# A two-layer decoder step: gated linear attention as one pipeline of 32 blocks, with a ring of five states, the next head's decays prepared in the present head, and the value units moved behind the gate units

## The diff under test

- **Order of units**: queries, keys, the gate's input, gates, and then the values. `to_tokens` of the last value tile stands behind the last product.
- **One pipeline**: `gla_head` and its loop give way to 32 blocks `m` written out on each engine. TensorE runs `outer(m+1)`, `outputs(m)`, `decayed(m+2)`, `turned(m-1)`, `sample_outer(m)`, `sample_read(m-1)`.
- **States**: `state_at` is a ring of five, so an update no longer overwrites what `outputs` reads. Both halves of `outputs` stand together.
- **Chunks' outer products**: `kdn` is one tile, and the two chunks use its rows 0 to 63 and 64 to 127 against the same rows of `Vo`, into PSUM banks 4 and 5.
- **Decays**: `qe`, `ke`, `bcum` get a second set (`QE2`, `KE2`, `BC2`, in free weight slots). Head h+1's exponentials and products stand behind blocks 1 to 5 of head h. `draw` moves from `tmp` to `scanm`.
- **Norm**: ACT applies 1/rms by a scaled copy; `g_o` is multiplied into silu(r) in `gate`, through two more columns of `vecT` (one more small load at the kernel's start). The samples' multiply by `gob` goes.
- **Samples**: the new state is written in place in `sst`, which has two buffers; the 8 reads of a head accumulate in PSUM (bank 7) and are copied once (`sample_kept`). The add into `osn` goes.
- **Loads**: the parts of `rT` come in two transfers, and out units 2 to 7 are split or loaded only when the pipeline's buffers are free.

The core of the diff:

```diff
@@ SyncE
+            def load_decay(h):
+                if h:
+                    sp.wait_ge(b_used, 2 * h)
+                sp.wait_ge(z_stored, 16 * (h + 1))
+                sp.dma_start(draw, bstore[:, h * SEQ:(h + 1) * SEQ]).then_inc(b_in, 16)
+            def load_states(h):
+                if h >= 2:
+                    sp.wait_ge(gla_stored, 16 * (h - 1))
+                    sp.wait_ge(s_out, NS * (h - 1))
+                sp.dma_start(sst[:, h % 2, :, :], state_gla[:, 0, h].rearrange("b k v -> k b v")).then_inc(s_in[h % 2], 16)
...
+            for h in range(NG):
+                if 0 < h < NG - 1:
+                    load_decay(h + 1)
                 sp.wait_ge(s_new, NS * (h + 1))
-                sp.dma_start(gla_sample[:, 0, h].rearrange("b k v -> k b v"), sout[:, :, :]).then_inc(gla_stored, 16)
+                sp.dma_start(gla_sample[:, 0, h].rearrange("b k v -> k b v"), sst[:, h % 2, :, :]).then_inc(gla_stored, 16)
+                if h + 2 < NG:
+                    load_states(h + 2)
...
@@ TensorE
+            def outer(m):
+                h, b = of(m)
+                pe.wait_ge(gb_kd, m + 1)
+                if m:
+                    pe.wait_ge(gb_state, 2 * m)
+                for c in range(2):
+                    rows = slice(CHUNK * c, CHUNK * (c + 1))
+                    last = pe.matmul(ps[:, 4 + c, 0:DV], kdn[rows, m % 2, :], Vo[rows, b, h * DV:(h + 1) * DV],
+                                     start=True, stop=True)
+                last.then_inc(gb_kv, 1)
...
+            for m in range(NM):
+                if m + 1 < NM:
+                    outer(m + 1)
+                outputs(m)
+                if m + 2 < NM:
+                    decayed(m + 2)
+                if m:
+                    turned(m - 1)
+                sample_outer(m)
+                if m:
+                    sample_read(m - 1)
...
@@ ScalarE
+            def scaled(m):
+                r = ss1[:, m % 2, 1:2]
+                link(act.activation(r, ss1[:, m % 2, 0:1], ACT.Ln, bias=eps[:, 0:1], scale=1.0 / DV))
+                link(act.activation(r, r, ACT.Exp, scale=-0.5))
+                if m >= 2:
+                    act.wait_ge(g_tr, m - 1)
+                act.activation(tmp[:, 0, DV * (m % 2):DV * (m % 2 + 1)], ps[:, 2 + m % 2, 0:DV], ACT.Copy, scale=r
+                               ).then_inc(gb_out, 1)
...
+            for m in range(NM):
+                h, b = of(m)
+                squared(m)
+                if m + 2 < NM:
+                    keys(m + 2)
+                scaled(m)
+                if h + 1 < NG:
+                    if b == 1:
+                        query_decay(h + 1)
+                    if b == 2:
+                        key_decay(h + 1)
+                    if b == 3:
+                        rest_decay(h + 1)
...
@@ VectorE
+            for m in range(NM):
+                h, b = of(m)
+                if m + 1 < NM:
+                    advanced(m + 1)
+                if m + 2 < NM:
+                    masked(m + 2)
+                if m:
+                    kept(m - 1)
+                sample_state(m)
+                if b == 1 and h:
+                    sample_kept(h - 1)
+                if h + 1 < NG:
+                    if b == 2:
+                        decay_diff(h + 1)
+                    if b == 3:
+                        query_decayed(h + 1)
+                    if b == 4:
+                        key_decayed(h + 1)
+                    if b == 5:
+                        rest_decayed(h + 1)
+                    if b == NB - 1:
+                        sample_masks(h + 1)
```

More of the change, by code:

```diff
@@ new lines, in _ @@
+            load_decay(1)
+            for i in range(2):
+                sp.wait_ge(r_stored[i], 16 * KT // 2)
+            sp.wait_ge(acc_done, T_IN[1] + 22)
+            load_states(0)
+            load_gates(0, 2, r_in[0])
+            load_states(1)
+            load_gates(2, KT, r_in[1])
+            for i in range(2, 4):
+                load_unit(V(U_OUT[1] + i), woo[:, :, i * P:(i + 1) * P])
+            for h in range(NG):
+                if 0 < h < NG - 1:
+                    load_decay(h + 1)
@@ new lines, in turned, with sample_outer @@
+            def turned(m):
+                pe.wait_ge(gb_out, m + 1)
+                if m:
+                    pe.wait_ge(g_trk, m)
+                pe.wait_ge(s_new, m + 1)
+                for e in range(2):
+                    last = turn(ps[:, 6, e * P:(e + 1) * P], tmp[:, 0, DV * (m % 2) + e * P:DV * (m % 2) + (e + 1) * P])
+                last.then_inc(g_tr, 1)
+            def sample_outer(m):
+                h, b = of(m)
+                if b == 0:
+                    pe.wait_ge(s_masks, h + 1)
+                if m:
+                    pe.wait_ge(s_new, m)
+                pe.matmul(ps[:, 6, DV:2 * DV], kmask[:, b, :], kvnat[:, NG * DK + h * DV:NG * DK + (h + 1) * DV],
+                          start=True, stop=True).then_inc(s_outer, 1)
@@ L1203, in _, with sample_read @@
+            def sample_read(m):
+                h, b = of(m)
+                pe.wait_ge(s_new, m + 1)
+                if b == 0 and h:
+                    pe.wait_ge(s_kept, h)
+                pe.matmul(ps[0:NS, 7, 0:DV], qmask[:, h % 2, b, :], sst[:, h % 2, b, :], start=(b == 0), stop=(b == NS - 1)
+                          ).then_inc(s_out, 1)
             all_read(pe, T_IN[1] + 25)
+            decayed(0)
             for i in range(12):
-                last = turn(ps[0:NS, i // 4, (i % 4) * P:(i % 4 + 1) * P],
+                last = turn(ps[0:NS, 3 + i // 4, (i % 4) * P:(i % 4 + 1) * P],
@@ new lines, in kept, with sample_state @@
+            def kept(m):
+                h, b = of(m)
+                if b == 0 and h < 2:
+                    dve.wait_ge(r_in[h], 16)
+                dve.wait_ge(g_tr, m + 1)
+                if m + 1 < NM:
+                    dve.wait_ge(s_outer, m + 2)
+                o = (slice(None), slice(2 * h, 2 * h + 2), slice(NS + b * P, NS + (b + 1) * P))
+                tt(qk1[o], ps[:, 6, 0:2 * P].rearrange("p (e n) -> p e n", e=2), rT[o], ALU.mult).then_inc(g_trk, 1)
+            def sample_state(m):
+                h, b = of(m)
+                if b == 0:
+                    dve.wait_ge(s_in[h % 2], 16 * (h // 2 + 1))
+                dve.wait_ge(s_outer, m + 1)
+                o = sst[:, h % 2, b, :]
+                stt(out=o, in0=o, scalar=dec_s[:, h, b:b + 1], in1=ps[:, 6, DV:2 * DV], op0=ALU.mult, op1=ALU.add
+                    ).then_inc(s_new, 1)
@@ L2187, in _ @@
+            kept(NM - 1)
+            sample_kept(NG - 1)
+            dve.wait_ge(s_kept, NG)
             sq = kmask[:, :, :].rearrange("p a n -> p (a n)")
```

430 lines of the change are left out of this document (197 added, 233 removed).

## The program it belongs to

```python
def gla_recurrence(q, k, v, g, s0):          # chunks of C = 64
    ...
    b = jnp.cumsum(g, axis=2)
    b_last = b[:, :, -1:]
    q_e = q * jnp.exp(b)
    k_e = k * jnp.exp(-b)
    k_d = k * jnp.exp(b_last - b)
    a = jnp.where(causal, jnp.einsum('bnihk,bnjhk->bnhij', q_e, k_e), 0.0)
    o_intra = jnp.einsum('bnhij,bnjhv->bnihv', a, v)
    decay = jnp.exp(b_last[:, :, 0])
    def step(s, xs):
        q_c, k_c, v_c, d_c = xs
        o_c = jnp.einsum('bihk,bhkv->bihv', q_c, s)
        s = d_c[..., None] * s + jnp.einsum('bjhk,bjhv->bhkv', k_c, v_c)
        return s, o_c
    ...
# odd_mixer: o = rms_norm(o, g_o) * silu(r), then o @ w_out
```

## The kernel as it stood

| | |
|---|---|
| median of 3 runs | 3104.16 us (3101.24 to 3106.28) |
| profiled execution, own time | 3110.86 us |
| its span | 3109.1 us |
| TensorE busy (matmul) | 2866.3 us, 92% |
| VectorE, ScalarE, GpSimd busy | 1345.2, 521.1, 878.4 us |
| mean granted TensorE clock | 0.959 of full |

### Its profile

One profiled execution on the slowest core, in us unless ns is written; L12 is line 12 of the kernel. 1 busy time (PEld: TensorE's weight loads), 2 busy tenths in 40 slices (PEclk: granted clock), 3 DMA queues, 4 the chain that ended last, 5 costly groups with the idle time before them and its releaser, 6 DMA issues.

```text
span 3109.1 us, 43146 instructions
## 1 busy us (share of the span) xinstructions
PE 2866.3 (92%) x16891; PEld 2522.8 (81%) x16891; DVE 1345.2 (43%) x2149; ACT 521.1 (17%) x789; POOL 878.4 (28%) x485
## 2 busy tenths in 40 slices
PE   5999979999989999999997999665798999999998
PEld 3899934445889999999997999432497999999998
DVE  4106655554363433434454013444435444444345
ACT  4100012223130110101113003222203001001000
POOL 2322144442223332233322232000032323333331
PEclk8999979999999999999998999887898999999999
DMA  7311267765313233232112113311121111111111
GB/s 302 108 48 41 83 186 216 215 203 182 124 62 95 69 104 100 68 96 68 55 41 89 50 41 102 116 51 56 41 77 34 44 38 54 47 35 53 47 40 61
DMA packets 208114, 275.38 MB, mean 89 GB/s; under 512 B 10740, under 2 KB 152837, under 8 KB 201192
## 3 DMA queue, kind: packets, MB, share of 16 engines
q1 hardware_dynamic: 205240, 257.60, 26.3%
q10 hardware_dynamic: 2592, 15.30, 1.2%
q0 software_dynamic: 144, 0.52, 0.0%
HBM read 245.37 MB, written 28.04 MB: 88 GB/s over the span
## 4 chain that ended last, share of the span: by engine, by line
PE 86%; DVE 7%; issue 2%; ACT 2%; DMA 2%; SPq 1%; DVEq 0%; ACTq 0%
PE ps L815 64%; PE ps L837 4%; PE ps L1086 2%; PE ps L1071 2%; PE ps L801 2%; PE ps L1046 2%; PE ps L1269 1%; PE ps L934 1%; PE ps L1113 1%; DVE xT L1680 1%; DVE sqsum L1626 1%; PE ps L1252 1%; PE ps L1258 1%; DMA out_dram<-tmp 1%; PE ps L1023 1%
## 5 line engine op out<-in xcount | busy, mean ns | idle before, releaser
L729 POOL CAST whi<-stage 128x1024 fp32r<-128x1024 f32 x194 | 208.0, 1072 | 1937.6 <-PE ps L815 1313.1
L815 PE MATMUL ps<-hh,whi 128*128 128x344 f32 x2832 | 606.4, 322 | 3.9 <-issue 2.6
L815 PE MATMUL ps<-hl,whi 128*128 128x344 f32 x2832 | 601.2, 320 | 0.0
L815 PE MATMUL ps<-hh,wlo 128*128 128x344 f32 x2832 | 597.6, 319 | 0.0
L730 POOL TENSOR_TENSOR wlo<-stage,whi 128x1024 fp32r<-128x1024 f32 x194 | 518.6, 2673 | 15.5
L815 PEld LDWEIGHTS ps<-hh,whi 128*128 128x128 f32 x2832 | 473.6, 188 | 22.7 <-issue 22.5
L815 PEld LDWEIGHTS ps<-hl,whi 128*128 128x128 f32 x2832 | 479.0, 189 | 0.0
L815 PEld LDWEIGHTS ps<-hh,wlo 128*128 128x128 f32 x2832 | 471.7, 188 | 0.0
L815 PE MATMUL ps<-hid_hi,whi 128*128 128x344 f32 x1536 | 330.7, 323 | 10.7 <-DVE xT L1680 10.7
L815 PE MATMUL ps<-hid_lo,whi 128*128 128x344 f32 x1536 | 326.3, 320 | 0.0
L815 PE MATMUL ps<-hid_hi,wlo 128*128 128x344 f32 x1536 | 324.6, 320 | 0.0
(11 more groups left out here) (311 smaller groups left out, 2567.6 us busy)
## 6 DMA issues: line engine op xcount, KB each, us to landing
stage<-in_w_ff_dram SPq DMA_DIRECT2D x128, 512.0 KB, 3.9
kpages<-in_cache_k_dram SPq DMA_DIRECT2D x128, 256.0 KB, 3.0
vpages<-in_cache_v_dram SPq DMA_DIRECT2D x128, 256.0 KB, 3.0
ada_late<-in_w_ada_dram SPq DMA_DIRECT2D x32, 1024.0 KB, 5.5
stage<-in_w_in_even_dram SPq DMA_DIRECT2D x25, 512.0 KB, 3.9
stage<-in_w_in_odd_dram SPq DMA_DIRECT2D x25, 512.0 KB, 3.8
xstore<-xT ACTq DMA_DIRECT2D x2, 4128.0 KB, 12.1
xT<-xstore SPq DMA_DIRECT2D x2, 4128.0 KB, 12.5
```

Of the source, the lines that this page charges most:

```text
L729: link(pool.tensor_copy(whi[:, u.c % 4, :], stage[:, u.c % 2, :]))
L815: last = pe.matmul(ps[:, 3 * t.par + c, 0:CH], w, x[:, c * CH:(c + 1) * CH], start=(k == 0 and q == 0), stop=(k == n - 1 and q == 2))
```

## On the chip

New time over old: 0.9654, so faster.

| | before | changed |
|---|---|---|
| median of the runs beside each other | 3104.73 us (4 runs) | 3002.18 us (2976.67 to 3007.97, 4 runs) |
| ratio | | 0.9654, 95% interval 0.9616 to 0.9692 |
| profiled execution: own time, span | 3110.86, 3109.1 us | 3004.46, 3002.7 us |
| the same kernel on another chip, 6 runs | 3102.17 us | 2986.14 us, ratio 0.9631 (0.9605 to 0.9657) |

What follows compares the result with a forecast made beforehand. TensorE was taken to bound the kernel, with its idle time and lower clock in the 282.8 us GLA stage to gain. 1.6 + 9.0 + 128 + 4 + 9.4 + 8.7 = 160.7 us, 122.1 less, gave 2982 us; range 2950 to 3018.

Steps and rivals of the forecast that it cites:

- likeliest case: GLA loop: TensorE sets the pace at about 4.0 us a block; 2965 to 3000 us, 62%.
- waits that I don't see, or the clock: Rival of a slower pipeline in the GLA loop: unseen waits or the lower clock, 3000 to 3020 us, 20%.
- the clock's digits in the stage stay at 7 or 8: Sign in the profile page's clock line for the GLA stage that would show the prediction wrong.
- A block, 4.0 us forecast: TensorE's time per loop block: 4.0 us, between 4.24 (`outer` pair not overlapping) and 3.80 (overlapping); 128 us for 32.
- Head waits, 6.4 us: Late sums of heads 2 and 3: ScalarE waits 4.9 us, TensorE loses about 3.2 us, twice.
- The copy of head 3's read and the last state's store lie beside it: At the stage's end, this copy and store were taken to add nothing to the 8.7 us.
- The lower clock, 4 + 3 us: First block at the lower clock, 4 us; lower clock following the waits at heads 2 and 3, 3 us.
- rival's first mechanism: In the slower-pipeline rival (20%): the lower clock holds for a third of the loop's blocks, 27 us.
- the new loop has no such gaps: Argument against the 3% case slower than before, where the clock stays low through the whole loop.
- The start, 9.0 us forecast: From the last product until TensorE is in step: 9.0 us where 26.6 stood, head 0's decays under value products.
- The end, 8.7 forecast: Behind the heads: 9.9 us less one multiply of 1.22, giving 8.7 us.
- Products elsewhere, +1.6 forecast: Ahead of the stage: z and `zs` products add 2.9 us, the last `to_tokens` leaves (1.3); +1.6 us.

Runs made afterwards that it cites:

- runs with full rows: `kdn` zero-padded to 128 rows per chunk, on the changed kernel (2986.9 us) and on the kernel with both head-boundary waits removed (2981.7 us).
- run with decays in two blocks: Next head's three exponentials in block 4, three products in block 5, on the kernel with both head-boundary waits removed: 2983.4 us.
- kernel with the early copy: Changed kernel, but VectorE copies a finished head's sample outputs ahead of its state updates; sums of heads 2 and 3 still loaded late: 2982.5 us.
- repeated run: The changed kernel run again, unaltered: 2986.14 us, ratio 0.9631.
- ring of three: Three states in the ring instead of five, on the kernel with both head-boundary waits removed: 2974.1 us.
- run with head 0 a unit earlier: Head 0's sums load, exponentials and products one value unit earlier, on the kernel with both head-boundary waits removed: 2970.6 us.

## Review

### Why the prediction was right, and which terms were off

In a block at the full clock the mechanism of the likeliest case (TensorE sets the pace) is what the trace shows. But 3002.18 us lies above that case's 2965 to 3000, in the band of the rival "waits that I don't see, or the clock" (3000 to 3020, 20%), and the clock is what added it. The sign "the clock's digits in the stage stay at 7 or 8" came true as well (8 and 6). So the number lies in the stated range because the range took in that rival; 2986.14 us on the other chip lies in the likeliest case's own. On the profiled execution's own scale the sum was 160.7 us, of which 1.6 lie ahead of the stage. The 159.1 us that remain measured 176.8, 17.7 more: start +4.6, end +1.2, loop +11.9. In the loop's 153.3 us, 32 blocks of 3.74 are 8.3 under the forecast, TensorE's pauses (4.2) 2.2 under, and the rest, the lower clock above all, is 29.4 where I had 7, 22.4 over.

*A block, 4.0 us forecast, 3.74 measured.* Both halves overlap as read from the earlier trace rows. The `outer` pair overlaps too, which no row had shown and which I priced between the bounds; the runs with full rows give it 0.23 us a block. So a block without it is 3.97, and not my upper bound of 4.24. The missing 0.27 are nearly all in the three turns of 128 columns: they now follow each other and take 0.42 us to the next start (0.11 and 0.31), where they took 0.44 for two and 0.27 for the third (at 2009.59). That also puts 3.74 below my lower bound of 3.80. VectorE's 1.9 (2.06 measured in a block without a piece of the decays) and 3.1 with one (3.02) held, and 2.5 for ScalarE was under my 2.8 to 3.0. The room was real but small: with all three products in one block, as in the run with decays in two blocks, the last comes too late for TensorE.

*Head waits, 6.4 us.* ScalarE's wait was right (3.96 for 4.9, and 4.2 and 5.1 in the kernel with the early copy; the store and two loads landed in 4.4, 5.2 and 6.0 us), and so was TensorE's loss by itself (2.13 and 3.10 for 3.2). The step that failed is "The copy of head 3's read and the last state's store lie beside it", and with it the silence on the same copy for the other heads: I took `sample_kept` for free, while `sample_read` of the next head waits for it. It costs 1.4 us at each of three boundaries and then hides most of the sums' wait (0.54 is left). Behind head 3 the copy is on the chain too (0.42 us, just ahead of the end's window). Together the pauses are 4.2 us here and 4.7 in the repeated run, near the 6.4 by luck of two mistakes against each other.

*The lower clock, 4 + 3 us.* This is the mis-sized term. In the profiled execution the lower level stayed for 58.0 us of the loop, and the steps 10 to 18 took 62.2 us instead of 33.7; of the 28.5 more, 2.8 are the two pauses, and 25.7 the clock. The prediction had the means for it only in its rival of the slower pipeline, at 27 us. That sizes the rival's first mechanism well. My reason against a low clock, "the new loop has no such gaps", is what failed: it has none of 13.6 us, but pauses of 1.4 us are enough, and the stretches begin at them. No kernel without a pause over 1.1 us had a stretch at half clock in its loop behind the first block (six profiles, the ring of three with its 1.02 us among them). Every profile with such pauses (seven) had one or two, each beginning between the pause's last 0.2 us and 1.6 us behind its end. Not every pause does it: 11 of 20 did. Of eleven stretches eight lasted 3.4 us, one 6.8, and two, both in the changed kernel, 34.1 and 58.0. Taking both waits away gave back 14.8 us of median, where the pauses alone sum to some 5.

The Trainium skill (TensorE: Matmul & The Clock Gate, HAM oscillation — how this bites in real kernels) shows long waits for data as what lets the clock fall in a real kernel. The trace agrees that pauses do it, but here pauses of 1.39 and 1.42 us were enough. Why the level stays down for tens of us in some executions, while TensorE is busy for 56.61 of 58.0 us, is open. That it begins at a pause is shown, that a pause makes it last is not, and whether unused rows or columns of the array have a part in it was not settled by the runs with full rows.

*The start, 9.0 us forecast, 13.6 measured.* "The decays of head 0 ... now lie under eight value products" failed in one piece: the exponentials do, the three products (3.4 us) don't, since VectorE has them between the last two `Vo` copies. The half clock adds 1.8 us to the scores and turns (0.77 + 2.68 against 0.22 + 1.43 in the run with head 0 a unit earlier); the rest of my list came out 0.6 lower. That run took the three products off the chain and measured 9.35.

*The end, 8.7 forecast, 9.9 measured.* The multiply is gone, but `kmask` takes 1.76 us and `hl` 1.97 beside GpSimd's splits, which now run there (8.54 us busy in that window, where the earlier trace rows had 0.00); before, the same two took 1.22 and 1.24. The reduction `ss`, with one input, stays at 1.22 between them. The Trainium skill (SBUF — State Buffer, SBUF: two separate sides) states that VectorE's operations with two inputs from SBUF and GpSimd lock each other out of a shared port pair; the longer rows and the unchanged one agree with it, as does the 1.20 us in the loop, and no run here took the splits away. That it costs this 1.2 us is argued, not shown.

*Products elsewhere, +1.6 forecast.* The stage starts at 1957.7 us, where it started at 1957.6, and what lies behind it takes 868.2 us where it took 868.7 (span less the stage's end): no term of this size can be seen.

### What to carry to other kernels

When TensorE is made dense, a single short pause in it costs more than its length, since the clock may fall behind it (at 11 of 20 pauses of 1.39 to 3.10 us here); so the last small waits are worth removing together. Two waits that end at the same place hide each other: with one removed the pauses in the loop still summed to 4.20 or 5.23 us instead of 4.74 and the time could not be told from the changed kernel's, with both removed it fell by 14.8 us. So a null result for one does not clear it. When a copy is moved to the end of an engine's part of a block, ask who may not overwrite its source until it is done.

### What the runs showed of the hardware

Products on disjoint row groups (64 rows each) run at once like those on disjoint column groups: the next product starts 0.63 us behind four instructions of 64 rows, and 0.97 us behind four of 128. A change of shape costs some 0.1 us a step (0.52 against 0.63 for the same L1275 behind full and half rows). And the lower clock level can last 58.0 us with TensorE busy for 98% of it.
